# Projection stage of a two-block model: weight low parts moved from VectorE to GpSimd, and the last long convolution's 14 taps moved from TensorE to VectorE

### What is the reference?

```python
u = rmsnorm(h, norm_mix_w[l])                    # h: 16 meta tokens + 512 tokens, width 1024
proj = u @ w_in[l]
z, xbc, dt_raw, conf_in = jnp.split(proj, ...)   # 1024, 2048, 16, 2048 columns
xbc = silu(causal_depthwise_conv(xbc, ssd_conv_w, ssd_conv_b))     # 4 taps
a, g = jnp.split(conf_in, 2, axis=-1)
h = causal_depthwise_conv(a * sigmoid(g), conf_conv_w, conf_conv_b)  # 31 taps
```

### What does the change do?

The low parts of the weights are computed on GpSimd with the same instruction: three at the start, then the low part of the dt weights, then one per further job as its high part comes. VectorE's queue has none of them. The last long convolution has all 29 taps on VectorE (taps 2 to 30, in five parts like the others). The diagonal matrices, their load, the 14 matmuls, `add_tail` and their semaphores go.

```diff
@@ stage_project, sync
-                sp.dma_start(diag, a["conf_diag"][:, CUT:CK, :]).then_inc(diag_in, 16)
@@ gpsimd
+                def low_part(n):
+                    pool.wait_ge(high, n + 1)
+                    pool.tensor_tensor(w_lo[:, n % RING, :, :], w[n % RING], w_hi[:, n % RING, :, :].bitcast(F32),
+                                       ALU.subtract).then_inc(low, 1)
+
+                pool.sem_inc(low, 1)
+                for n in range(1, RING):
+                    low_part(n)
                 pool.wait_ge(dt_high, 1)
                 pool.tensor_tensor(wdt_lo[:], wdt[:], wdt_hi[:].bitcast(F32), ALU.subtract).then_inc(dt_low, 1)
+                for n in range(RING, JOBS):
+                    low_part(n)
@@ tensor
-                pe.wait_ge(diag_in, 16)
-                pe.wait_ge(g_ready, ROUNDS)
-                pe.wait_ge(*released(JOBS - 4))
-                for k in range(CUT, CK):
-                    mm = pe.matmul(ps[:, 2 * (JOBS % 4), :], diag[:, k - CUT, :], gated[:, LAST % 2, k:k + T],
-                                   start=(k == CUT), stop=(k == CK - 1))
-                mm.then_inc(tail_done, 1)
@@ vector
-                def low_part(n):
-                    dve.wait_ge(high, n + 1)
-                    dve.tensor_tensor(w_lo[:, n % RING, :, :], w[n % RING], w_hi[:, n % RING, :, :].bitcast(F32),
-                                      ALU.subtract).then_inc(low, 1)
-
-                    seg, end = (SEG, CK) if i < LAST else (LAST_SEG, CUT)
-                    for k in range(2 + part * seg, min(2 + part * seg + seg, end)):
+                    for k in range(2 + part * SEG, min(2 + part * SEG + SEG, CK)):
...
-                def add_tail():
-                    y = c.yT[:, KD + LAST, :]
-                    dve.wait_ge(conv_end, ROUNDS)
-                    dve.wait_ge(tail_done, 1)
-                    dve.tensor_tensor(y, y, ps[:, 2 * (JOBS % 4), :], ALU.add)
-
-                dve.sem_inc(low, 1)
-                for n in range(1, RING):
-                    low_part(n)
...
-                        if n < JOBS:
-                            low_part(n)
...
-                add_tail()
```

### What did one profiled run look like?

The page is one execution under the profiler, slowest core; times in us unless marked ns, Lnnn a source line. Parts: engine busy times, 40 slices in busy tenths (PEclk is TensorE's granted clock), DMA queues, the critical chain, the costliest instruction groups (busy, mean ns, idle before and its releaser), DMA issues. The chain is left out here.

```text
span 3072.2 us, 44569 instructions
## 1 busy us (share of the span) xinstructions
PE 2901.2 (94%) x16510; PEld 2388.6 (78%) x16510; DVE 2149.2 (70%) x3537; ACT 1363.7 (44%) x1943; POOL 630.1 (21%) x500
## 2 busy tenths in 40 slices
PE   8999899999999999999999899699999999999997
PEld 7997688999998888888888786576666666666763
DVE  6998856993985888888888756765455654556642
ACT  4544724343983333333333335454434544454442
POOL 0000304454002322222222100111111212122110
PEclk9999999999999999999999999799999999999999
DMA  5331124344576999999999604499997999999996
GB/s 147 83 83 42 66 73 134 117 141 150 227 280 256 380 347 347 337 341 344 346 345 339 235 26 146 178 370 413 404 406 274 394 416 401 406 408 408 407 397 259
DMA packets 191684, 835.16 MB, mean 272 GB/s; under 512 B 19686, under 2 KB 101222, under 8 KB 148704
## 3 DMA queue, kind: packets, MB, share of 16 engines
q1 hardware_dynamic: 164736, 681.91, 57.3%
q0 software_dynamic: 26784, 151.02, 13.8%
HBM read 785.68 MB, written 56.10 MB: 274 GB/s over the span
## 5 line engine op out<-in xcount | busy, mean ns | idle before, releaser
L3892 DVE TENSOR_TENSOR moe_w_lo<-all_raw,moe_w_hi 128x2048 fp32r<-128x2048 f32 x116 | 263.0, 2287 | 71.5 <-ACT moe_w_hi L3716 71.3
L1953 POOL DMA_INDIRECT experts_pair<-in_peer_pairs,experts_slot x128 | 146.4, 1144 | 547.4 <-DVE all_h L2137 535.6
L3716 ACT ACTIVATE moe_w_hi<-all_raw 128x2048 fp32r<-128x2048 f32 x116 | 219.6, 1916 | 80.5 <-DMA all_raw<-in_w_moe 67.4
L2033 ACT ACTIVATE experts_wu_hi<-all_wu 128x1024 fp32r<-128x1024 f32 x128 | 135.8, 1061 | 247.0 <-PE experts_Y L1985 238.3
L3559 PE MATMUL moe_GU<-moe_w_hi,moe_x_lo 128*128 128x512 f32 x512 | 201.6, 394 | 0.0
L3558 PE MATMUL moe_GU<-moe_w_lo,moe_x_hi 128*128 128x512 f32 x512 | 201.6, 394 | 0.0
L3557 PE MATMUL moe_GU<-moe_w_hi,moe_x_hi 128*128 128x512 f32 x512 | 201.3, 393 | 0.0
L2111 DVE TENSOR_TENSOR experts_wu_lo<-all_wu,experts_wu_hi 128x1024 fp32r<-128x1024 f32 x128 | 156.8, 1225 | 60.3 <-ACT experts_wu_hi L2033 58.1
L1379 POOL TENSOR_TENSOR score_w_lo<-all_hT,score_w_hi 128x1024 fp32r<-128x1024 f32 x59 | 146.0, 2477 | 256.7 <-DVE all_x_lo L1528 132.6
L1974 PE MATMUL experts_H<-all_x_hi,experts_wd_hi 128*128 128x384 f32 x504 | 169.1, 336 | 2.3 <-DVE experts_wd_lo L2107 2.3
L1976 PE MATMUL experts_H<-all_x_hi,experts_wd_lo 128*128 128x384 f32 x504 | 169.2, 336 | 0.0
(11 more groups left out here) (663 smaller groups left out, 7778.2 us busy)
## 6 DMA issues: line engine op xcount, KB each, us to landing
all_raw<-in_w_moe SPq DMA_DIRECT2D x116, 2048.0 KB, 16.6
all_h<-in_w_moe SPq DMA_DIRECT2D x38, 2048.0 KB, 17.5
all_hT<-in_w_moe SPq DMA_DIRECT2D x38, 2048.0 KB, 17.4
all_wu<-in_peer_pairs SPq DMA_DIRECT2D x64, 1024.0 KB, 8.5
all_hT<-in_peer_wdT SPq DMA_DIRECT2D x122, 512.0 KB, 9.7
peer_gates<-gates_out SPq DMA_DIRECT2D x6, 4096.0 KB, 12.1
experts_gt<-peer_gates SPq DMA_DIRECT2D x32, 768.0 KB, 9.6
all_hT<-in_w_in SPq DMA_DIRECT2D x40, 512.0 KB, 3.9
```

The source lines that it names most:

```text
L3716: act.activation(w_hi[p % RING][:], piece_of(r, p), ACT.Copy).then_inc(w_high, 1)
L3892: dve.tensor_tensor(w_lo[p % RING][:], piece_of(r, p), w_hi[p % RING][:].bitcast(F32), ALU.subtract).then_inc(w_low, 1)
```

### How long did it take before?

| what | us |
|---|---|
| median of 3 runs | 3078.74 (3069.91 to 3080.06) |
| the profiled execution, its own time | 3073.96 |
| its span, first to last instruction | 3072.2 |
| TensorE busy in it | 2901.2 |
| VectorE busy | 2149.2 |
| ScalarE busy | 1363.7 |
| GpSimd busy | 630.1 |

### What was predicted before the run?

VectorE was taken to bound the projection stage, TensorE close behind. Terms -36.6 + 71.4 + 1.0 = +35.8 us, plus 1 for the SSD stage, took 3074.0 to 3110.8; forecast 3112 us with the execution-to-median gap in view, range 3101 to 3126.

### Faster or slower?

The kernel now needs 0.98% more time.

The changed kernel took 3106.41 us (median of 4 runs, 3104.59 to 3107.53), the kernel before in the same series 3077.32 (3069.91 to 3080.06). The ratio is 1.0098, 95% interval 1.0079 to 1.0117: about 29 us slower. The profiled execution took 3106.52 us against 3073.96 before, 32.6 us more.

A forecast was written before the change was run, and what follows sets the result against it.

The forecast's parts named there:

- VectorE sets the stage's end: Projection stage: VectorE's sequence, with ScalarE's last SiLU behind it, closes the stage at 280.01 us; TensorE is close behind.
- +1.5 us: After the first round's second gate (64.72), VectorE waits for ScalarE's two first taps, with no short convolutions to cover it.
- The 7.7 us of waiting for high parts: Projection stage: VectorE's idle time for ScalarE's high parts, which only low parts need, goes: -7.7 us.
- P: Projection stage: VectorE's loss per GpSimd low part beside two-SBUF-input work, taken as 2.1 us, bounds 0 and 2.40.
- The 1.0 us for low part 5: Projection stage: GpSimd finishes this low part at 41.25, against a first tap at 40.22, costing 1.0 us.
- The SSD stage: Stage after the projection: TensorE enters after longer idle time, its clock lower for small products: +1 us, bounds 0 and 3.
- The step that failed: Projection stage's end: removing diagonal products, their load and add_tail, all beside VectorE's end, was put at no gain.
- Taps run through: Rival, projection stage: GpSimd does not hold VectorE, TensorE leads with 29.3 us per round: 3060 us, chance 0.07.
- GpSimd is kept out: Rival, projection stage: back-to-back taps give GpSimd no turn, rounds up to 54 us: 3210 us or more, chance 0.03.
- TensorE's granted clock: Rival, projection rounds: standing drops the clock to 1.2 GHz; 3 us more in six rounds gives 3130 us, chance 0.04.
- Half hidden: Rival, projection stage: many low parts fall into unseen pauses, P acts as about 1.1: 3078 us, chance 0.03.
- TensorE's standing: Projection stage: with VectorE's rounds at 35.1 us, TensorE idles about 6 us per round and some 20 at the end.

The follow-up runs named there:

- taps_only: Against the changed kernel, low parts stay on VectorE, with all 29 taps of the last convolution there too: 3080.15 us, ratio 1.0019.
- double_low: The changed kernel with every low part from the fifth tile on computed twice on GpSimd: 3187.08 us, ratio 1.0358.
- psum_sums: The changed kernel with the long convolutions' running sums in PSUM and three pairs of banks for the jobs instead of four: 3063.21 us, ratio 0.9964.
- thin_low: The changed kernel, but GpSimd subtracts only 128 of 1024 columns of each low part from the fifth tile on: 3062.96 us, ratio 0.9963.
- after_spare: The changed kernel with 14 unused float32 matmuls on TensorE behind its last projection job: 3110.92 us, ratio 1.0113.
- psum_dve_low: Running sums in PSUM and three pairs of banks, all 29 last taps and the low parts on VectorE: 3081.77 us, ratio 1.0022.
- low_only: Against the kernel before, low parts moved to GpSimd, last convolution's 14 taps still diagonal products on TensorE: 3101.77 us, ratio 1.0087.

### Why was the prediction right, point by point, and where it was not?

The time lies in the range (3101 to 3126), 5.6 us below the forecast. The 3112 us is not quite its own sum: 3110.8 and the 4.8 us between execution and median that are named beside it make 3115.6. That the lower figure was put brought it nearer by luck.

- *VectorE sets the stage's end.* It did, before and after: no idle time on VectorE from the first tap on except 1.50 us at 70.53, the wait that was named for that place with +1.5 us. The 7.7 us of waiting for high parts are gone. The low parts taken away and the 14 taps added did what the sum said; taps_only measured the taps alone with 9.3 us.
- *P.* Taken as 2.1, measured 2.14 in steady rounds and 2.13 in double_low. The 1.0 us for low part 5 was 0.9 (the tap at 41.09 took 1.63 instead of 0.75). The stage was forecast with +35.8 us and grew by 36.4. The Trainium skill's rule (SBUF — State Buffer, "Who interferes with whom") that VectorE contends with a reading GpSimd instruction when it has two SBUF inputs, and not with at most one outside the two-port modes, agrees with psum_sums: 748 ns per tap at the median, 758 at most. By the letter of the same page of the Trainium skill (section "SBUF: two separate sides"), where the one that starts first has the shared pair for its whole instruction, the price would have been 2.40 us; measured it was 2.14, and the measurement decides.
- *The SSD stage.* +1 us was taken, +2.8 stands between the two profiles, but the second profile of the unchanged kernel has 90.0 us there against 87.1. The granted clock of that stage's first 30 us was 0.94 in the one profile of the kernel before and 0.83 in the other, 0.86 in the changed kernel; it varies without the change, and none of the 2.8 us can be put down to it.
- *The step that failed:* "The diagonal products, their load of 0.9 MB (128 x 14 x 128 floats) and add_tail go; all three lie beside VectorE's end and give nothing." In the stage that holds. But the term was mis-sized: 28 matmuls fewer in TensorE's stream made the end of the program 7.5 us shorter (29.7 to 22.2), with the two pieces of "issue" all but gone. The range was wide enough for it. With it the whole sum, with the 1 us for the SSD stage, is 35.8 + 1 - 7.5 = 29.3 us, against 29 measured between the medians.
- *The rivals.* "Taps run through" fell, but thin_low and psum_sums show the time it was worked out for, 3060 us: they took 3063. "GpSimd is kept out" was taken for a whole stage and found in 2 of 34 low parts, on the path in one execution of after_spare. The sentence that the earlier trace rows would let one VectorE instruction through between two of GpSimd's was right for queued ones and not for every first one. TensorE's granted clock did fall to 0.66 in the round with the 25 us wait, but never on the path. "Half hidden" did not happen: 32 of the 34 low parts held VectorE at once and the other two later.
- *TensorE's standing.* The "about 6 us per round and some 20 us at the end" did not come so: it stood 6.1 us at 121 and 25.3 us at 212, 1.0 us or less in the other rounds, and some 15 us at the end. VectorE led, so the time did not depend on it.

### What carries over to other kernels?

Before work is moved from VectorE to GpSimd, look at what VectorE does meanwhile and where its inputs lie: beside instructions with two SBUF inputs the move cost 2.14 us for each 1.135 saved. Give VectorE's running sums a place in PSUM and the same move becomes a gain: psum_sums and psum_dve_low differ in it alone, with ratios of 0.9964 and 1.0022, some 18 us. And since a freed engine may leave another in the lead, work out that engine's round as well, as TensorE's 29.3 us here.

### What did the runs show of the hardware that was not expected?

- VectorE's overlapping taps can keep a GpSimd instruction waiting for 13.4, 21.6 or 15.0 us, until something breaks the stream; taps that came every 0.78 instead of 0.663 us kept none longer than 1.87 us. The 13.4 us came back at the same place in low_only and after_spare (13.37 and 13.38), the 21.6 us came back in after_spare in its last round, and in low_only not at all.
- Not only two-input instructions were held. In the dt steps at 124.79 VectorE's one-input TENSOR_SCALAR took 2.33 us beside a low part, where it takes 0.2 us in the kernel before (and 2.06 us beside a low part in psum_sums):

```profile
124.79 2.33 DVE L469 TENSOR_SCALAR proj_e<-proj_e 128x80 f32<-128x80 f32 x1
127.16 2.29 DVE L470 TENSOR_SCALAR proj_e<-proj_e 128x80 f32<-128x80 f32 x1
```

- 28 matmuls more or fewer in one stage changed the last 30 us of the program by 7 us, 2.8 ms later.
